# Inner norms and the gate of the second block moved into the stages beside them, the output projection split into two halves of its sum, and the state-space heads run two ahead

**Profiler page.** How to read it: one execution, slowest core, us unless ns; L and a number is a source line. 1 busy time by engine, 2 the same in 40 slices (tenths; PEclk the granted TensorE clock), 3 DMA queues, 4 the chain that set the end, 5 groups by cost and what they waited for, 6 DMA issues and landing times. The chain is left out here.

```text
span 2470.5 us, 28751 instructions
## 1 busy us (share of the span) xinstructions
PE 2180.6 (88%) x11288; PEld 1502.4 (61%) x11288; DVE 1221.6 (49%) x2508; ACT 499.2 (20%) x1158; POOL 463.0 (19%) x427
## 2 busy tenths in 40 slices
PE   3988898988999998989798889999999996459987
PEld 3667676777633335668677677633336865358765
DVE  5677578787444431131678787544422204541033
ACT  1131111565200001131211565100001002210021
POOL 2000013644233310000023554333310000000000
PEclk8988999999999999999999998999999998679988
DMA  9849577999899995122687999799993410043310
GB/s 382 302 188 362 193 278 289 369 373 372 308 416 415 415 363 186 65 70 98 226 315 268 380 380 361 308 415 416 415 361 128 139 68 1 1 161 117 131 69 18
DMA packets 165543, 625.13 MB, mean 253 GB/s; under 512 B 16816, under 2 KB 26704, under 8 KB 132512
## 3 DMA queue, kind: packets, MB, share of 16 engines
q1 hardware_dynamic: 108704, 419.51, 44.5%
q0 software_dynamic: 55296, 201.35, 21.1%
q10 hardware_dynamic: 1408, 2.43, 0.3%
HBM read 621.35 MB, written 1.05 MB: 252 GB/s over the span
## 5 line engine op out<-in xcount | busy, mean ns | idle before, releaser
L495 PE MATMUL bank<-h_fm,big 128*128 128x256 f32 x2208 | 500.7, 390 | 82.5 <-ACT h_fm L276 40.6
L495 PEld LDWEIGHTS bank<-h_fm,big 128*128 128x128 f32 x2208 | 432.6, 197 | 149.3 <-issue 88.1
L1074 PE MATMUL bank<-big,h_fm 128*128 128x256 f32 x2048 | 465.5, 383 | 0.0
L1135 PE MATMUL bank<-big 128*128 128x512 f32 x1024 | 456.4, 599 | 0.0
L1074 PEld LDWEIGHTS bank<-big,h_fm 128*128 128x128 f32 x2048 | 384.9, 192 | 49.1 <-issue 0.8
L1034 POOL DMA_INDIRECT big<-in_peer_u,fetch x192 | 230.3, 1200 | 857.2 <-DMA fetch<-fourth 585.9
L1135 PEld LDWEIGHTS bank<-big 128*128 128x128 f32 x1024 | 189.6, 190 | 266.2 <-issue 266.1
L1034 POOL DMA_INDIRECT big<-in_peer_v,fetch x192 | 201.5, 1049 | 377.9 <-DVE big L1313 115.6
L1301 DVE SCALAR_TENSOR_TENSOR big<-big,h_tok 128x1024 f32<-128x1024 f32 x128 | 153.1, 1223 | 53.9 <-DMA big<-in_peer_u,fetch 45.1
L1060 PE MATMUL bank<-big,h_fm 128*32 128x256 f32 x2048 | 135.8, 424 | 20.1 <-DMA big<-in_peer_ut 20.0
L565 DVE COPY big<-bank 128x512 f32<-128x512 f32 (+2 forms) x38 | 25.0, 657 | 255.4 <-PE bank L495 167.9
(11 more groups left out here) (303 smaller groups left out, 2003.7 us busy)
## 6 DMA issues: line engine op xcount, KB each, us to landing
big<-in_peer_ut SPq DMA_DIRECT2D x128, 1024.0 KB, 7.9
big<-in_peer_v SPq DMA_DIRECT2D x128, 1024.0 KB, 9.2
big<-in_ada_t SPq DMA_DIRECT2D x96, 512.0 KB, 5.5
big<-in_w_in SPq DMA_DIRECT2D x10, 2048.0 KB, 12.0
big<-in_even_w_in SPq DMA_DIRECT2D x10, 2048.0 KB, 8.9
big<-in_peer_wq SPq DMA_DIRECT2D x8, 2048.0 KB, 11.3
big<-in_odd_w_in SPq DMA_DIRECT2D x8, 2048.0 KB, 8.4
big<-in_w_out SPq DMA_DIRECT2D x4, 2048.0 KB, 11.0
```

The source lines that it names most:

```text
L495: last = nc.tensor.matmul(m.ps[i % 8][:, h * T:(h + 1) * T], w[:, k, f:f + P], act_in[:, k, :], start=(k == 0), stop=(k == kchunks - 1))
L1074: end = nc.tensor.matmul(out, m.h_fm[:, c, P:T], u_slots[(GROUPS * r + g) % SLOTS][:, c, :], start=(c == 0), stop=(c == C - 1), skip_group ...
L1135: end = nc.tensor.matmul(m.ps[6 + x][:], w[:, key, 0:P], v_slots[(U_LOADS + n) % SLOTS][:, j, x * BANK:(x + 1) * BANK], start=(key == 0), ...
```

**Timings so far.**

| stretch (us of the span) | what runs | PE busy | DVE busy | granted TensorE clock |
|---|---|---|---|---|
| 0 to 30 | setup | 6.42 | 14.59 | 0.90 |
| 30 to 100 | first input projection | 54.93 | 48.43 | 0.87 |
| 2020 to 2040 | end of in2 | 20.00 | 0.00 | 1.00 |
| 2060 to 2080 | ssd_prepare, ssd begins | 11.72 | 12.68 | 0.69 |
| 2080 to 2100 | ssd | 19.32 | 16.41 | 1.00 |
| 2100 to 2120 | norm_ssd, gla_decays begins | 7.83 | 7.90 | 0.83 |
| 2120 to 2140 | gla_decays | 1.67 | 14.51 | 0.50 |
| 2140 to 2160 | gla_states, gla_out | 16.02 | 8.58 | 0.50 |
| 2160 to 2180 | gla_out, norm_gla | 17.50 | 6.35 | 0.55 |
| 2180 to 2202 | norm_gla, gate_gla | 0.00 | 19.93 | 0.61 |
| 2202 to 2232 | out2 | 29.61 | 0.98 | 0.94 |
| 2232 to 2264 | out2 | 30.87 | 2.10 | 1.00 |

**Reference program.**

```python
def ssd_gla_layer(x, norm_w, w_in, ..., w_out):
    h = rms_norm(x, norm_w)
    u = h @ w_in                                      # 1024 -> 5408 columns
    z_a, xbc, dt_raw, q_b, k_b, v_b, gate_lr, g_b = split_cols(u, EVEN_SPLITS)
    xbc = silu(causal_depthwise_conv(xbc, conv_w, conv_b))
    ...
    y_a = ssd_chunked_scan(xs, dt, a, bm, cm, d)      # 16 heads of 64
    y_a = rms_norm(y_a * silu(z_a), ssd_norm_w)       # one norm over 1024 features
    ...
    log_decay = log_sigmoid(gate_lr @ gate_w2 + gate_b) / 16
    o_b = gla_chunked(q_b, k_b, v_b, log_decay)       # 8 heads, values of 128
    o_b = rms_norm(o_b, gla_norm_w) * silu(g_b)       # a norm per head, then the gate
    return x + concatenate([y_a, o_b]) @ w_out        # 2048 -> 1024

def second_block(x, ...):
    x = ssd_gla_layer(x, ...)
    x = moba_layer(x, ...)        # rms_norm, 1024 -> 4096, attention, 1024 -> 1024
    return rms_norm(x, final_norm)
```

**Change tried.**

- `norm_ssd`, `norm_gla` and `gate_gla` no longer exist as stages. The squares and sums of the state-space norm run within `ssd`; its root, reciprocal and scaling run within `gla_decays`. The load of `gate_w2` moves from `gla_decays` to `ssd`.
- The gate is multiplied within `gla_out` (the silu is multiplied by the raw output, before the norm), and so are the squares and sums of the head norms. Their roots, reciprocals and scaling run at the head of `out2`.
- `out2` multiplies, for its first two units, the half of the sum that comes from the state space (8 chunks) first, and then the half that comes from the heads, chunk by chunk as they are scaled. Its first two weight loads start in `gla_states`; the other two wait until the head norms are done.
- `ssd` has three buffers where it had two, and forms the products of a head two turns after its sums.
- Every `Norm` takes the root straight from PSUM (epsilon as bias, the division as scale), without the DVE's mean operation. In a projection ACT takes this root before it issues the loads of the gating; before, it did so after them. The table of roots is loaded ahead of the last squares. The silu of the convolution runs ahead of the last four evacuations of in2. Of the first layer's weights the second slot is loaded at the start of in1 and not in setup.

```diff
-            start_loads(nc, m, m.weight_ring, ahead[0:1])
-            side_loads(nc, m, sp, SIDE_FIRST + SIDE_SLOTS)
-            start_loads(nc, m, m.weight_ring, ahead[1:2], 1)
+            start_loads(nc, m, m.weight_ring, ahead)
+            side_loads(nc, m, sp, SIDE_FIRST)
...
+    def reciprocals(self, dve, g):
+        nc, m, s = self.nc, self.m, self.m.sem
+        dve.wait_ge(s.norm_root, g + 1)
+        nc.vector.reciprocal(m.norm_rstd[:, g, :], m.norm_root[:, g, :]).then_inc(s.norm_rstd, 1)
+
+    def chunks(self, dve, g):
+        nc, m, s = self.nc, self.m, self.m.sem
+        dve.wait_ge(s.norm_rstd, g + 1)
+        for c in range(g * self.width, (g + 1) * self.width):
+            nc.vector.scalar_tensor_tensor(out=self.dst[:, c, :], in0=self.src[:, c, :], scalar=self.gain[:, c:c + 1],
+                                           in1=m.norm_rstd[:, g, :], op0=ALU.mult, op1=ALU.mult).then_inc(s.norm_scaled, 1)
+
+    def scale(self, dve):
...
         nc, m, s = self.nc, self.m, self.m.sem
         for g in range(self.sets):
-            act.wait_ge(s.norm_mean, g + 1)
-            nc.scalar.activation(m.norm_root[:, g, :], m.norm_mean[:, g, :], ACT.Sqrt).then_inc(s.norm_root, 1)
+            nc.scalar.activation(m.norm_root[:, g, :], m.ps[self.bank + g][:, 0:T], ACT.Sqrt, bias=m.eps[:, 0:1],
+                                 scale=1.0 / (self.width * P)).then_inc(s.norm_root, 1)
         if self.shift is not None:
             for c in range(C):
...
+
+
+class HeadNorms(Norm):
+
+
+    BANKS = (0, 1, 6, 2)
+
+    def __init__(self, nc, m, raw, src, dst, gain):
+        super().__init__(nc, m, src, dst, gain)
+        self.raw, self.parts = raw, 1
+
+    def square(self, h):
+        self.nc.scalar.activation(self.squares[:, h, :], self.raw[:, h, :], ACT.Square).then_inc(self.m.sem.squared, 1)
+
+    def sum(self, pe, h):
+        nc, m = self.nc, self.m
+        pe.wait_ge(m.sem.squared, h - h % 2 + 2)
+        nc.tensor.matmul(m.ps[self.BANKS[h // 2]][:, (h % 2) * T:(h % 2 + 1) * T], m.ones[:], self.squares[:, h, :], start=True, stop=True)
+
+    def finish(self, act):
+        nc, m, s = self.nc, self.m, self.m.sem
+        for n in range(C // 2):
+            nc.scalar.activation(m.root[:, 2 * n:2 * n + 2, :], m.ps[self.BANKS[n]][:].rearrange("p (c t) -> p c t", c=2), ACT.Sqrt,
+                                 bias=m.eps[:, 0:1], scale=1.0 / P).then_inc(s.norm_root, 1)
+
+    def scale(self, dve):
+        nc, m, s = self.nc, self.m, self.m.sem
+        for h in range(C):
+            dve.wait_ge(s.norm_root, h // 2 + 1)
+            nc.vector.reciprocal(m.rstd[:, h, :], m.root[:, h, :]).then_inc(s.norm_rstd, 1)
+            dve.wait_ge(s.norm_rstd, h + 1)
+            nc.vector.scalar_tensor_tensor(out=self.dst[:, h, :], in0=self.src[:, h, :], scalar=self.gain[:, h:h + 1],
+                                           in1=m.rstd[:, h, :], op0=ALU.mult, op1=ALU.mult).then_inc(s.norm_scaled, 1)
 
 
...
@@ -349,58 +382,8 @@
             norm.scale(dve)
...
                     sp.wait_ge(s.pe_done, sum(len(x[2]) for x in loads[:n - slots + 1]))
-                if n == 3 and head is not None and ring is m.weight_ring:
+                if n == (2 if kchunks > C else 3) and head is not None and ring is m.weight_ring:
                     sp.wait_ge(s.norm_scaled if head.parts == 1 else s.norm_inner, C)
...
+                w = views[units[i][0] % slots]
+                for k in range(part * C, (part + 1) * C):
+                    if part and i == 0:
+                        head.ready(pe, k - C)
+                    for f in range(2):
+                        last = nc.tensor.matmul(m.ps[banks[i]][:, f * T:(f + 1) * T], w[:, k, f * P:(f + 1) * P], act_in[:, k, :],
+                                                start=(k == 0 and f == 0), stop=(k == kchunks - 1), skip_group_check=True)
+                return last
+
...
+                if kind == "halves":
+                    last = None
+                elif kind == "token":
...
+                if kind == "halves":
+                    if i == 1:
+                        half(0, 0)
+                        half(1, 0)
+                        half(0, 1).then_inc(s.pe_done, 1)
+                        half(1, 1).then_inc(s.pe_done, 1)
+                else:
...
         @block.scalar
         def _(act):
+            if head is not None:
+                head.finish(act)
             if gating is not None:
                 gating.load(act)
-            if head is not None:
-                head.finish(act)
             for i in by_engine["act"]:
+                if beside is not None and i == by_engine["act"][-4]:
+                    beside[2](act)
                 act.wait_ge(s.pe_done, i + 1)
                 units[i][5](view(i)).then_inc(s.act_done, 1)
                 if router is not None and i == 1:
                     router.copy(act)
...
                 gating.roots(act, len(by_engine["act"]))
-            if beside is not None:
-                beside[2](act)
 
         if gating is not None or pool_work is not None:
             @block.gpsimd
...
 
     with stage("ssd") as block:
+        @block.sync
+        def _(sp):
...
+
         @block.vector
         def _(dve):
             def steps(h):
 
-                if h >= 2:
-                    dve.wait_ge(s.scores_ready, h - 1)
-                b = h % 2
+                if h >= 3:
+                    dve.wait_ge(s.scores_ready, h - 2)
+                b = h % 3
                 nc.vector.tensor_scalar(a.steps[:, b, 0, :], m.after[:], a.dta[:, 0, h:h + 1], None, ALU.mult)
                 nc.vector.tensor_scalar(a.steps[:, b, 1, :], m.after[:], a.dta[:, 1, h:h + 1], None, ALU.mult)
...
-                nc.vector.tensor_tensor(a.ya[:, c, :], a.ya[:, c, :], a.z_silu[:, c, :], ALU.mult)
-
...
+                nc.vector.tensor_tensor(a.ya[:, c, :], a.ya[:, c, :], a.z_silu[:, c, :], ALU.mult).then_inc(s.scaled, 1)
+
+            for i in range(SSD_HEADS + 4):
                 if i < SSD_HEADS:
                     steps(i)
-                if 1 <= i < SSD_HEADS + 1:
-                    mix(i - 1)
-                if i >= 3 and (i - 3) % 2:
-                    out((i - 3) // 2)
+                if 2 <= i < SSD_HEADS + 2:
+                    mix(i - 2)
+                if i >= 5 and i % 2:
+                    out((i - 5) // 2)
 
...
                 if i < SSD_HEADS:
                     sums(i)
-                if i >= 1:
-                    products(i - 1)
+                if i >= 2:
+                    products(i - 2)
+            pe.wait_ge(s.dve_done, 5)
+            for c in range(C):
...
         def _(act):
+            def squares(c):
+                act.wait_ge(s.scaled, c + 1)
...
-
-
-def gla(nc, m, stage, gate_w2):
+                if h >= 3:
+                    act.wait_ge(s.probs_ready, h - 2)
+                nc.scalar.activation(a.decay[:, h % 3, :], m.ps[h % 4][:, 0:W3], ACT.Exp).then_inc(s.exp_done, 1)
+                if h >= 7 and h % 2:
+                    squares((h - 7) // 2)
+            table_of_roots(nc, m)
+            for c in range(5, C):
...
@@ -1625,10 +1645,6 @@
     chunks = lambda x: x.rearrange("p f (n t) -> p (f n) t", t=GLA_CHUNK)
     wide = lambda col: col.to_broadcast([P, F4 * NC, GLA_CHUNK])
     with stage("gla_decays") as block:
-        @block.sync
-        def _(sp):
-            nc.sync.dma_start(a.w2[:], gate_w2).then_inc(s.loaded, 16)
-
...
         def _(dve):
             link = chain(dve, s.dve_step)
+            inner.reciprocals(dve, 0)
...
             dve.wait_ge(s.log_ready, 1)
 
             link(nc.vector.scalar_tensor_tensor(out=a.gl[:], in0=a.gl[:], scalar=0.0, in1=a.g_ln[:], op0=ALU.min, op1=ALU.subtract))
...
@@ -1693,6 +1711,9 @@
             nc.scalar.activation(a.g_chunk[:], chunks(a.gcs[:])[:, :, GLA_CHUNK - 1:GLA_CHUNK].rearrange("p g o -> p (g o)"), ACT.Exp)
 
     with stage("gla_states") as block:
...
@@ -1761,6 +1782,8 @@
                     scores(i)
                 if i >= 1:
                     out(i - 1)
+            for h in range(HEADS):
...
 
-            for i in range(HEADS + 1):
+            def gate(h):
...
+                if h:
+                    act.wait_ge(s.dve_done, h)
+                    heads.square(h - 1)
+            act.wait_ge(s.dve_done, HEADS)
+            heads.square(HEADS - 1)
+            table_of_roots(nc, m)
...
-    a.steps, a.decay, a.mix = take(2, 3, P), take(2, 384), take(2, 384)
+    a.steps, a.decay, a.mix = take(3, 3, P), take(3, 384), take(3, 384)
...
-    ssd(nc, m, stage, d["even_a_log_2"], d["even_dt_bias_2"], d["even_d_skip_2"])
-    norm(nc, m, stage, "norm_ssd", a.ya, m.h_fm, C, vec(m.v_ssd))
+    norm_ssd = Norm(nc, m, a.ya, m.h_fm, vec(m.v_ssd), bank=4)
+    a.w2 = work[0:16, 8200:8712]
+    ssd(nc, m, stage, d["even_a_log_2"], d["even_dt_bias_2"], d["even_d_skip_2"], d["even_gate_w2_2"].rearrange("l r n -> (l r) n"),
+        norm_ssd)
 
...
```

(108 more changed lines are left out.)

26 lines of the change are left out of this document (8 added, 18 removed).

**Predicted.** Where the change acts, a chain across engines and barriers, not throughput, was taken to set the pace. Savings there and in the projections and norms, less 2 us of stall, sum to 53 us, hence 2414 us, range 2400 to 2430 us.

**After the run.** Faster: a run takes 3.0% less time than it did.

The changed kernel took 2393.52 us (median of 4 runs, 2389.87 to 2400.3) beside 2466.99 us for the kernel before (2464.95 to 2471.05). The ratio is 0.9703, 95% interval 0.9678 to 0.9729, so it is 73 us faster. The prediction had the direction, but its 2414 us were 20 us too slow, and the lower end of its range of 2400 to 2430 us was still 6 us above the measured time.

The account below looks back on a forecast made before the run.

Parts of the forecast that it names:

- norm behind the state space: From the last state-space output to the DVE's first gate operation: 18.1 us, an estimated 5.5 us left, saving 12.5 us.
- From the end of the linear attention to the first product of the output projection: End of gla_out to out2's first product: of 29.6 us, eight sums and a barrier stay, so 22 us go.
- The scaling of the heads behind the finished halves: Head of out2: 8 x 2.2 us on the DVE run beside 14 us of PE products; under 2 us of stall.
- State space two heads ahead: In ssd: removes the DVE's wait of 0.5 us per pair of heads and some at both ends, saving 3.5 us.
- ScalarE's root ahead of its four load issues: In two in1 stages: ACT takes the root before issuing loads, saving about 4 us in each.
- The earlier silu: At the end of in2: running the silu earlier saves 4 us.
- The dropped mean operation and the earlier table of roots: In seven norms: dropping the 0.45 us mean operation gives 3 us; the table of roots gives some 2 us.
- The rival, the half clock lasting through the output projection: In out2: 60 us of products take 120 us at half clock, total about 2474 us; chance of slower 0.03.

**Why the prediction was right in direction and too small in size.**

The prediction looked for the gain in the second block and its neighbours and summed it to 53 us, for a time of 2414 us. The kernel gained 73 us. Some 53 us of them come from what the prediction counted, above all from two chains taken out of stages of their own: the norm behind the state space (12.3 us) and the head norms with the gate ahead of the output projection (23.5 us). The other 20 us come from one move: in each of the two expert stages, which work in rounds counted from 0, the exponential of the gates on ScalarE (ACT) in rounds 1 and 5 went from ahead of the gelu of the round's first half to behind that of its last half, and the prediction gave this nothing. With that exponential alone put back, the changed kernel took 2410.96 us, 53.5 us less than the kernel before at 2464.44; with it alone moved, the kernel before took 2444.11 us, 20.3 us less. So what the prediction left out is worth 20 us, and that put the time outside its range. That the rest of the change came out at the predicted 53 us is in part luck. Outside the expert stages the profiled executions were 45 to 51 us shorter. The remaining 3 to 8 us would have to lie in the expert stages, where the time from round 9 on differs by up to 8 us between executions with the same code. Some terms were too large and others too small.

The failed step is an omission: the sum has no term for the expert stages and gives no reason for leaving them out. The change moved two lines in a stage that takes 700 us per layer, and the description of the change calls this a change of place only. The exponential itself takes 0.31 us. What an operation costs on an in-order queue is not its length but what it waits for, with everything behind it held. In the kernel before, ACT stood at four exponentials for 49.2 us in all, until VectorE (DVE) had chosen its top values, and the gelu that TensorE (PE) needed stood behind it; at one of them PE lost 8.0 us. In the trace of the kernel before those 49.2 us stand as idle time ahead of the exponential, ended by the DVE, so they could be read before the change was built. In the Trainium skill, "PSUM — Partial Sum Buffer", section "Engine vs sequencer instructions", the queues of ScalarE, VectorE and GpSimd are called strict FIFO; the trace agrees, with a gelu held behind an exponential that waited 15.1 us, for an estimated 10.7 us after its own input was ready (in the changed kernel that gelu starts 7.7 us after the one before it; here it started 18.4 us after).

It was the wait and not the place: with the exponential at its old place in the round, between the gelus, but one round later, the kernel took 2389.04 us, and ACT did not wait at any of the four. The two table loads around it, 1.28 us each, disappear in ACT's slack: ahead of the next gelu ACT still waited 4.38 us for PE. The Trainium skill, "ScalarE activation tables: per-element evaluation and per-set limits", section "What a function is on this engine", puts one ACT_TABLE_LOAD at 1283 ns between functions of different sets; each of the four loads ahead of the exponentials took 1283 ns here.

Of the 49 us of waiting only 20 reached the end. ACT has slack in each round before PE needs it: of the 15.1 us in round 5 PE lost 8.0. And the DVE, which had used PE's stall to catch up, cost 3 us again in round 7 of each layer, where PE now waits for it (3.0 us in the first layer). Against that, PE's clock fell over the stall, and the 16 records behind it took 4.75 us instead of 3.62.

The steps that were counted, one by one:

- The norm behind the state space, 12.5 us expected. From the last output to the first gate operation 18.2 us became 5.9, a gain of 12.3. Right.
- From the end of the linear attention to the first product of the output projection, 22 us expected. 29.6 us became 6.1, a gain of 23.5. Right; the eight sums took 5.7 us and not 7.
- The scaling of the heads behind the finished halves, a loss of up to 2 us expected. There was none, and the stage became 1.5 us shorter (61.5 to 60.0 us), because the clock was at its full level from the first product: the first 16 records had taken 5.18 us, others 3.62. Summing each unit in order instead cost 12 to 16 us, since PE then went at the DVE's 2.2 us per head and its clock fell to 0.69. So hiding the scaling behind the other half was what made the removal of the stages pay in full.
- State space two heads ahead, 3.5 us expected, 1.8 measured (35.4 to 33.5 us from the first to the last operation of the DVE in that stage). The step was mis-sized: the DVE's wait was not only latency. A pair of heads went from 3.95 to 3.74 us, and there PE shows no idle time between its products, so it is the limit and deeper buffers would give no more.
- ScalarE's root ahead of its four load issues, 4 us in each of two projections. In the second layer 3.0 us arrived. In the first layer the first product came 3.6 us sooner, but in the profiled execution nothing of it was left at the start of the experts: from 110 to 140 us the mean clock was 0.77, where three other executions with the same code ahead of the experts had 0.89 to 0.94. In those three the experts started at 255 to 256 us instead of 260, so 4 to 5 us arrived.
- The earlier silu, 4 us expected, 3.8 measured.
- The dropped mean operation and the earlier table of roots, 5 us expected. Mixing and out1 of the second layer became 1.2 us shorter together, the second query and the last stages not at all, and the next input projection (in3) 1.3 us longer. There the first product came 0.4 us sooner after the stage's first transfer, but the first 256 records took 58.35 us instead of 56.96, at a clock of 0.91 instead of 0.95 over the first 36 us. This term was too large; why the clock was lower there was not tried.
- The rival, the half clock lasting through the output projection, did not come: the clock was 1.00 over its whole first stretch, although it was 0.50 in the linear attention ahead until 2120 us. It rose during the eight sums of the head norms, 2.7 us ahead of the first product.

**What to carry to other kernels.**

Read every hunk of a diff against the waits of the stage it lies in, however small: moving a 0.3 us operation in an in-order queue can be worth 20 us when it waits there for a slower engine and others need what stands behind it. Put an operation with a late input behind those whose inputs are ready. The place mattered only for this wait: the table load on either side of it, 1.28 us each, was needed at each of the places tried and cost nothing measurable between the gelus. And when a chain is moved to the head of a matmul stage, give the stage a part of its sum that does not need the chain; here 14 us of finished half, and the next half taken head by head, hid 17.5 us of scaling and kept the clock up.

**What was not expected of the hardware.**

Stretches with short stalls cost more than the stalls. With the first two units of the output projection summed in order PE was idle for 1 to 1.5 us in each 2.2 us, the granted clock was 0.69 over 20 us, and the next 16 records, at 0.59, took 6.16 us where they take 3.62. On the other hand, in the changed kernel PE was busy without a gap at 0.50 from 2100 to 2120 us (20.00 of 20 us), the clock was 1.00 from 2120 on, and a barrier with 1.2 us without PE work left it there. In the kernel before PE had stood for 22 us at that point, and the output projection began at 0.50.
